# Odd output projection with both token tiles on each weight tile, three products placed in the attention stage, and another order of the local stage's sums

### Which function is being tuned?

```python
for l in range(2):
    h = rms_norm(x, norm_pre[l]); mem_n = rms_norm(mem, mem_norm[l])
    y = even_layer(h, mem_n, ...) if l % 2 == 0 else odd_layer(h, mem_n, ...)
    x = x + rms_norm(y, norm_post[l])

def even_layer(...):   # latent attention, local (window 128) attention, memory attention
    parts = split_cols(h @ w_in, EVEN_SPLITS)
    return concat([o_mla * silu(g_mla), o_swa * silu(g_swa), o_mem * silu(g_mem)]) @ w_out

def odd_layer(...):    # compressed + selected + window (512) attention, memory attention
    parts = split_cols(h @ w_in, ODD_SPLITS)
    return concat([o_nsa * silu(g_nsa), o_mem * silu(g_mem)]) @ w_out
```

### What was edited?

It has four parts. In the even input projection the local keys' job uses banks 4 and 5 instead of 2 and 3 and no longer waits for the first queries to be turned. In the local stage, four of the eight right sums move from the stage's beginning into the first job's VectorE step; the two left sums that were there move behind the second job, and the far and cross sums each move back. In the odd attention stage a last job of three products begins token tile 0, upper half, in bank 7. The odd output projection then goes through the weight tiles once, with both token tiles on each, in banks 6 and 7 and 0 and 1.

```diff
+                        if "heads_out" in job:
+                            pe.wait_ge(out_done, job["heads_out"])
...
-        row = lambda t: PS[:, 2 * t:2 * t + 2, :].rearrange("p b n -> p (b n)")
-        bank = lambda n: (4, 5, 6, 7, 0, 1)[n % 6]
+        row_banks = ((6, 7), (0, 1))
+        row = lambda t: PS[:, row_banks[t][0]:row_banks[t][1] + 1, :]
+        halves = lambda view: view.rearrange("p (b n) -> p b n", b=2)
+        bank = lambda n: (4, 5, 2, 3, 6, 7)[n % 6]
...
-                for t in range(2):
-                    for k in range(KT):
-                        if t == 0:
-                            pe.wait_ge(wo_in[k], 16 * len(row_runs(k)))
-                        for c in range(2):
-                            ins = nc.tensor.matmul(PS[:, 2 * t + c, :], oT[:, k, t * P:(t + 1) * P], wo(k)[:, c * HALF:(c + 1) * HALF],
+                for k in range(KT):
+                    pe.wait_ge(wo_in[k], 16 * len(row_runs(k)))
+                    for t in range(2):
+                        for c in range(1 if t == 0 and k < begun else 2):
+                            ins = nc.tensor.matmul(PS[:, row_banks[t][c], :], oT[:, k, t * P:(t + 1) * P], wo(k)[:, c * HALF:(c + 1) * HALF],
                                                    start=k == 0, stop=k == KT - 1)
-                    ins.then_inc(y_done, 1)
+                        if k == KT - 1:
+                            ins.then_inc(y_done, 1)
...
-    def local_keys(pe, b):
-        pe.wait_ge(first_turned, 2)
-        return project("feat", wsl[:, 0], b, None)
-    even_jobs.append((cols(we, (0, E_KSWA, P)), local_keys, copy_out(flat2(swk))))
+    even_jobs.append((cols(we, (0, E_KSWA, P)), "feat", copy_out(flat2(swk))))
-    even_banks = lambda n: {0: 0, 1: 2, 2: 4, 3: 6, 4: 0, 5: 2}.get(n - first_job, 2 * (n % 2))
+    even_banks = lambda n: {0: 0, 1: 2, 2: 4, 3: 6, 4: 0, 5: 4}.get(n - first_job, 2 * (n % 2))
...
+    def near_sums(js):
+        for j in js:
+            nc.vector.tensor_tensor(right_1[:, j, :], hT_12[:, j, :], hT_11[:, j, :], ALU.subtract)
+            nc.vector.drain()
+            nc.vector.tensor_tensor(right_2[:, j, :], hT_22[:, j, :], right_1[:, j, :], ALU.subtract).then_inc(right_made, 1)
+        return nc.vector.drain()
+
     def right_sums(dve):
-        for j in range(H):
-            nc.vector.tensor_tensor(right_1[:, j, :], hT_12[:, j, :], hT_11[:, j, :], ALU.subtract)
-            dve.drain()
-            nc.vector.tensor_tensor(right_2[:, j, :], hT_22[:, j, :], right_1[:, j, :], ALU.subtract).then_inc(right_made, 1)
-        dve.drain()
+        near_sums(range(H // 2))
...
-            after[0] += [far_sum(0), far_sum(1)]
-            after[1] += [far_sum(2), far_sum(3)]
-            after[2] += [cross_sum(0), cross_sum(1)]
+            own = block_sums(nc.vector, left_of(3, 1), left_sums)
+
+            def first_left():
+                nc.vector.wait_ge(left_made, 1)
+                own[2]()
+                return own[3]()
+            after[0] += [first_left]
+            after[1] += [far_sum(0), far_sum(1)]
+            after[2] += [far_sum(2), far_sum(3), cross_sum(0), cross_sum(1)]
             after[3] += [cross_sum(2), cross_sum(3)]
...
-            def rest_of_first(bank):
-                nc.vector.wait_ge(left_made, 1)
-                own[2]()
-                return own[3]()
-            p1["dve"], p1["dve_us"] = rest_of_first, 1.4
+            p1["dve"], p1["dve_us"] = lambda bank: near_sums(range(H // 2, H)), 2.8
...
-            p3["sums"], p7["sums"], p4["sums"] = (base,), (base, base + 1, base + 2), (base + 3, base + 4)
+            p3["sums"], p7["sums"], p4["sums"] = (base + 1,), (base + 1, base + 2, base + 3), (base + 3, base + 4)
...
+    ODD_BEGUN = 3
+    out_order = [b for b in nsa_plan["bursts"] if b["last"]]
+
+    def odd_begun(bank, m):
+        nc.tensor.wait_ge(odd_out["wo_in"][m], 16 * len(odd_rows(m)))
+        return nc.tensor.matmul(PS[:, bank, :], oT[:, m, 0:P], odd_wo(m)[:, HALF:D], start=m == 0, stop=False)
+    nsa_jobs.append(dict(name="begun", role=None, i=0, c=1, mm=ODD_BEGUN, us=WIDE_US, emit=odd_begun, end_by=nsa_plan["steps"] - 1, not_before=0,
+                         heads_out=1 + max(n for n, b in enumerate(out_order) if b["k"] == 0 and b["i"] < ODD_BEGUN)))
```

More of the change, by code:

```diff
@@ L1579, in _, with output_by_sevens @@
                 copy(QB - 1)
-    def output_by_sevens(tag, post_gain, x_src, out_dst, row_runs, wo, queue, left_sums, right_sums):
+    def output_by_sevens(tag, begun, post_gain, x_src, out_dst, row_runs, wo, queue, left_sums, right_sums):
         xt_w, y_w, g_w, sq_w = carve(2 * D, 4 * D, D, D)
@@ L1665, in _ @@
                         act.drain()
-                    nc.scalar.activation(sq_w, row(t), ACT.Square, accum_out=stat[:, t:t + 1]).then_inc(sq_done, 1)
+                    nc.scalar.activation(halves(sq_w), row(t), ACT.Square, accum_out=stat[:, t:t + 1]).then_inc(sq_done, 1)
                     root(t)
@@ L1737, in _ @@
                     mean(t)
-                    scale(yt[:, t, :], row(t), t, slice(0, D)).then_inc(scaled, 1)
+                    nc.vector.scalar_tensor_tensor(out=halves(yt[:, t, :]), in0=row(t), scalar=stat[:, t:t + 1], in1=halves(g_w),
+                                                   op0=ALU.mult, op1=ALU.mult).then_inc(scaled, 1)
                     add_skip(t)
@@ L2342, in trunk @@
         if at == 0:
-            own = block_sums(nc.vector, left_of(3, 1), left_sums)
-            def rest_of_first(bank):
-                nc.vector.wait_ge(left_made, 1)
-                own[2]()
-                return own[3]()
-            p1["dve"], p1["dve_us"] = rest_of_first, 1.4
+            p1["dve"], p1["dve_us"] = lambda bank: near_sums(range(H // 2, H)), 2.8
             p6["made"] = (left_made,)
             p6["emit"] = first_cross
-            p3["sums"], p7["sums"], p4["sums"] = (base,), (base, base + 1, base + 2), (base + 3, base + 4)
+            p3["sums"], p7["sums"], p4["sums"] = (base + 1,), (base + 1, base + 2, base + 3), (base + 3, base + 4)
         elif at == 1:
@@ L2759, in trunk @@
                     setup_pool=nsa_clear, stage_us=4.0)
-    output_by_sevens("o1", a["norm_post"][1], x1_dram, a["out"], odd_rows, odd_wo, odd_out, hT_t[:, 0:6 * SEQ],
+    output_by_sevens("o1", ODD_BEGUN, a["norm_post"][1], x1_dram, a["out"], odd_rows, odd_wo, odd_out, hT_t[:, 0:6 * SEQ],
                      (oT_t[:, 8 * SEQ:10 * SEQ], oT_t[:, 10 * SEQ:12 * SEQ], hT_t[:, 6 * SEQ:8 * SEQ], work[:, 13 * D:15 * D]))
```

### What did one profiled run look like?

How to read it: one execution, slowest core, us unless ns; L and a number is a source line. 1 busy time by engine, 2 the same in 40 slices (tenths; PEclk the granted TensorE clock), 3 DMA queues, 4 the chain that set the end, 5 groups by cost and what they waited for, 6 DMA issues and landing times. The chain is left out here.

```text
span 1595.5 us, 21574 instructions
## 1 busy us (share of the span) xinstructions
PE 1540.3 (97%) x7420; PEld 929.9 (58%) x7420; DVE 671.3 (42%) x1897; ACT 592.8 (37%) x1592; POOL 539.7 (34%) x509
## 2 busy tenths in 40 slices
PE   7999999999899999999999999999999999999998
PEld 6665555555455555554444488567667667667443
DVE  3453445343554444453443301235345345444634
ACT  5232445353433333332221212356456456456111
POOL 0011335254533332333000100456556456546400
PEclk9999999999999999999999999999999999999999
DMA  8510310100111111134111903110010010100322
GB/s 260 130 66 3 74 24 1 24 1 1 27 28 27 27 28 27 53 109 143 53 53 43 240 27 83 37 28 15 1 41 15 2 41 15 28 15 2 132 79 79
DMA packets 110725, 82.98 MB, mean 52 GB/s; under 512 B 51424, under 2 KB 99808, under 8 KB 110208
## 3 DMA queue, kind: packets, MB, share of 16 engines
q1 hardware_dynamic: 107920, 71.82, 16.4%
q0 software_dynamic: 2384, 9.08, 2.0%
q10 hardware_dynamic: 288, 0.49, 0.1%
HBM read 68.27 MB, written 11.01 MB: 50 GB/s over the span
## 5 line engine op out<-in xcount | busy, mean ns | idle before, releaser
L1093 POOL TENSOR_SCALAR work_odd<-work_odd 128x64 f32<-128x64 f32 (+8 forms) x224 | 260.5, 1177 | 199.4 <-DVE work_odd L1165 167.4
L1093 POOL TENSOR_SCALAR work<-work 128x256 f32<-128x256 f32 (+7 forms) x160 | 197.8, 1239 | 337.6 <-DVE work L1162 337.2
L776 PE MATMUL PS<-hT,w_slots 128*128 128x512 f32 x544 | 258.8, 594 | 4.3 <-DVE queries L2505 1.8
L1144 DVE CUSTOM_DVE_ANT_0 PS<-PS,work_odd 128x64 f32<-128x64 f32 (+4 forms) x192 | 105.3, 558 | 186.4 <-PE PS L992 176.4
L1054 ACT ACTIVATE work<-PS 128x256 f32<-128x256 f32 (+3 forms) x192 | 80.5, 433 | 253.0 <-PE PS L1020 252.6
L1054 ACT ACTIVATE work_odd<-PS 128x384 f32<-128x384 f32 (+3 forms) x228 | 99.6, 462 | 175.1 <-PE PS L1020 174.2
L992 PE MATMUL PS<-keys,queries 128*128 128x512 f32 (+4 forms) x512 | 138.7, 394 | 0.0
L1063 ACT ACTIVATE work_odd<-PS,work_odd 128x64 f32<-128x64 f32 (+8 forms) x224 | 123.7, 557 | 29.7 <-DVE work_odd L1144 27.9
L776 PEld LDWEIGHTS PS<-hT,w_slots 128*128 128x128 f32 x544 | 92.7, 191 | 65.5 <-issue 64.6
L992 PEld LDWEIGHTS PS<-keys,queries 128*128 128x128 f32 x512 | 84.1, 190 | 51.3 <-issue 39.4
L1063 ACT ACTIVATE work<-PS,work 128x257 f32<-128x257 f32 (+9 forms) x160 | 91.9, 574 | 50.7 <-DVE work L1153 27.8
(11 more groups left out here) (344 smaller groups left out, 2326.1 us busy)
## 6 DMA issues: line engine op xcount, KB each, us to landing
w_slots<-w_mem_kv SPq DMA_DIRECT2D x16, 512.0 KB, 4.3
w_slots<-w_in_odd SPq DMA_DIRECT2D x13, 512.0 KB, 4.6
w_slots<-w_in_even SPq DMA_DIRECT2D x12, 512.0 KB, 4.4
work<-x SPq DMA_DIRECT2D x8, 512.0 KB, 8.8
w_slots<-w_in_even SPq DMA_DIRECT2D x16, 256.0 KB, 4.6
work<-w_out_even SPq DMA_DIRECT2D x8, 512.0 KB, 6.5
work_odd<-x SPq DMA_DIRECT2D x8, 512.0 KB, 4.3
x_scratch<-work_odd SPq DMA_DIRECT2D x8, 512.0 KB, 2.9
```

Source lines behind the costliest of these rows:

```text
L776: return nc.tensor.matmul(PS[:, bank, :], w[:, m, :], hT[:, m, cut], start=m == 0, stop=m == KT - 1)
L1093: ins = nc.gpsimd.tensor_scalar(cut, cut, coef[:, p["col"]:p["col"] + 1], None, ALU.mult)
L1144: ins = nc.vector.tensor_tensor_reduce(out=lg, in0=lg, in1=u["tr"]["bias"](p), scale=1.0, scalar=3e38, op0=ALU.add, op1=ALU.min, accum_out=mn)
```

### What were the times without the change?

| | us |
|---|---|
| median of 3 runs | 1596.56 (1594.46 to 1596.62) |
| the profiled execution's own time | 1597.32 |
| its span | 1595.5 |
| PE busy | 1540.3 (97%) |
| DVE busy | 671.3 (42%) |
| ACT busy | 592.8 (37%) |
| POOL busy | 539.7 (34%) |
| mean granted TensorE clock | 0.996 of full speed |

### What happened to the run time?

Run time went down by 0.55%.

The changed kernel takes 1587.6 us (median of 5 runs, 1586.52 to 1588.75) against 1596.49 us (5 runs, 1594.46 to 1596.62): the ratio is 0.9945, with a 95% interval from 0.9933 to 0.9957, or 8.8 us less (6.9 to 10.7). On another chip the same pair gave 1589.2 against 1597.09 us (ratio 0.9950, 0.9937 to 0.9964).

The account below looks back on a forecast made before the run. The prediction took TensorE, busy 97% of the span, to bound the kernel. Its terms, 2.0 + 1.5 + 1.9 + 0.7 = 6.1 us, led from 1596.6 to about 1590.8, rounded to 1591.0 us; range 1588.0 to 1594.2.

Parts of the forecast that it names:

- The change can win only what TensorE stands idle: Whole kernel: gain limited to TensorE's idle time at the four places touched; no arithmetic is taken away.
- The wait of 2.03 us ahead of the local keys' products: Local keys, even input projection: wait for VectorE's turned first queries goes, as banks 4 and 5 emptied earlier; 2.0 us.
- The first exponential of the local stage comes 1.5 us forward: Local stage's start: four right sums and two left ones move later, bringing the exponential about 1.5 us forward.
- Some tenths: Local stage: far and cross sums come one job later, which may give back some tenths of a us.
- The three products begun in the attention stage cover 1.9 us of its waits: Odd attention's last units: three products of 0.86 us cover several waits, 3.0 us in sum; 1.9 us taken.
- The projection's wait of 0.72 us for weights vanishes: Odd projection: wait for the fifth weight tile goes, with three products in hand and 3.4 us per further tile; 0.7 us.
- No new wait from the later sum of token tile 0: Odd projection: first token tile's sum comes some 10 us later, its bank is wanted 13.7 us later; no new wait.
- The sum of 6.1 us: Whole kernel: 2.0 + 1.5 + 1.9 + 0.7 us, from 1596.6 to about 1590.8 us, rounded to 1591.0.

Follow-up runs that it names:

- the odd part: Only the three products begun in the odd attention and the odd projection's order changed, against the kernel before: 1594.33 us, ratio 0.9992 (0.9983 to 1.0001).

### Why the prediction came out too small

The direction was right and the size was not: 5.5 us were forecast, 8.8 us measured (6.9 to 10.7), and the time of 1587.6 us lies 0.4 us below the range. On a second chip the gain was 8.0 us (5.7 to 10.1). The main cause of the surplus is TensorE's clock. In this kernel the clock falls from 2.4 to 1.2 GHz at some of TensorE's own gaps, and each such fall cost 1.1 to 1.7 us more than the gap, once 2.7 us. The change shortens the two gaps that set it off most often. The proof is a kernel of before in which both gaps were filled at once with products that nobody reads, with no wait shortened. Its clock fell at neither place; its median was 1593.97 against 1597.09 us, and by the ratio it was 3.7 us faster (2.1 to 5.3).

Over the eight traces, the fall is found so:

| gap of TensorE | clock falls at it |
|---|---|
| 4.96 us at the local stage's start (four traces) | in 4 of 4 |
| the same place with the new order of sums, 2.01 us left (three traces) | in 0 of 3 |
| the same place filled, 0.67 us left (one trace) | in 0 of 1 |
| 2.03 us at the local keys (four traces) | in 3 of 4 |
| the same place with 0.66 us left (four traces, one of them filled) | in 0 of 4 |
| 1.37 us at the latent attention's start, in every trace | in 0 of 8 |
| 1.48 us at 303 us, in every trace | in 2 of 8 |
| 1.47 and 0.87 us at the odd attention's start, in every trace | in 2 of 8 |
| the short waits at the odd attention's end | in 4 of 8 |

The price comes from rows at both clocks. The latent attention's stretch takes 260.39 us with a fall and 258.75 without, and the keys' products 15.67 and 13.97 us. From the local stage's start to a fixed row at 630 us it is 210.77 us with the gap filled, and 211.90, 212.01, 212.14 and 213.48 us in the four traces with a fall.

The Trainium skill describes this under TensorE: Matmul & The Clock Gate, in "What's actually happening" and "HAM oscillation": half rate is the array's default state, activity releases it, and a kernel whose matmuls pause for data starts again at half rate. The traces here agree in that, with 0.66 of full speed in the 5 us that hold the 4.96 us gap's end, and they show it for gaps of 2.03 us too. The length of the gap alone does not decide: 2.01 us at the local stage never set it off. What TensorE did ahead of the two gaps differs, transposes at the keys and products of 128x512 at the local stage, and no run varied that.

All runs, and not the eight traces alone, can be asked through the mean granted clock, which every run lists. On the second chip it was 0.9938 before (13 runs), 0.9962 in the filled kernel (9) and 0.9964 in the changed one (5). A thousandth of it over 1595 us is 1.6 us where TensorE is busy. So, as an estimate, the clock gave the filled kernel 3.9 us (1.0 either way) and the changed one 4.2 us (1.4 either way).

Point by point:

- "The change can win only what TensorE stands idle": this is the step that failed. It left out what a gap costs behind its end. By the table's frequencies and the prices above, the two places alone are worth 3/4 of 1.7 us at the keys and 1.1 to 2.7 us, 1.6 in the mean, at the local stage, about 2.9 us together, as an estimate.
- The wait of 2.03 us ahead of the local keys' products, at the end of the even input projection, vanishes wholly: mis-sized. It is 0.67 us after, since the products also wait for ScalarE's copy of the job two before, which ends at 140.59 us. From the key's transposes to the next stage's start the traces give 18.46 us before and 17.12 after, 1.34 us. Alone, this part made the kernel 2.1 us faster (0.6 to 3.5), and its mean clock was the same within the noise (0.9948 against 0.9946).
- The first exponential of the local stage comes 1.5 us forward: right, 12.51 to 11.06 us into the stage. "Some tenths" given back by the later sums: right too, 0.5 us. To the row at 630 us it is 210.77 us with the gap filled and 209.81 with the new order, both at full clock, so 0.96 us is kept. Alone, this part made the kernel 2.7 us faster (1.3 to 4.1); its mean clock rose from 0.9946 to 0.9957, which is 1.8 us as an estimate, and with the 0.96 us makes up the 2.7.
- The three products begun in the attention stage cover 1.9 us of its waits: right. The attention's end grows by 0.73 us and the projection shrinks by 2.57, which is 1.84 us. Alone, the odd part gave 1.3 us (-0.2 to 2.7), which agrees.
- The projection's wait of 0.72 us for weights vanishes: this term was none of the change's. The old order shows no such wait in three other traces. In the new order without the begun products the projection up to its block products takes 29.24 us, and in the old order 29.24 us too where the clock falls at the same place. The wait was one execution's, as a wait of 0.70 us for weights at the even output projection was; together with what surrounds them they make about 1.9 us of the 9.7 us between the two first traces.
- No new wait from the later sum of token tile 0: right. From the first block product to the end it is 79.64 us in both.
- The sum of 6.1 us, taken from 1596.6, gives 1590.5 us and not 1590.8. Rounded up to 1591.0 it leaves 0.5 us for the later sums, by luck just what they took.

The terms that the rows support sum to 1.34 + 0.96 + 1.84 = 4.1 us, less than the 6.1 that the prediction summed. The clock's 2.9 us by the table, or 4.2 by the mean clocks, on top give 7.0 to 8.3 us, inside both measured intervals. That the forecast missed its range by only 0.4 us is luck: the forecast gain of 5.5 us has 1.4 us too much in its idle terms, which hid part of the 2.9 to 4.2 us that it left out.

### What carries over to other kernels?

Where TensorE is 97% busy, look at the granted clock in narrow windows at each of its gaps. The mean of one trace, 0.996, and the profile's line of 40 slices, all nines, don't show it, while single gaps cost 1.7 us more than their length; only means over many runs do (0.9938 and 0.9962). A gap that can't be closed can be filled with products that nobody reads: with two gaps filled this kernel was 0.23% faster. And a wait for a transfer of under a microsecond that stands in one trace needs a second trace before it goes into a sum.

### What did the runs show of the hardware?

- A gap of 2.03 us sent TensorE's clock to half in three of four traces, one of 2.01 us at another place in none of three, and one of 1.48 us in two of eight. A fall can also come without a gap: around 107 us there is no idle time in TensorE's rows, and still all eight traces have a stretch at half clock (0.53 to 0.75 in the window from 105 to 110 us). It begins within the last rows or up to 0.4 us behind the end of 16 matmuls of 32 rows by 384 columns, 5.44 us long in the trace of before; no run here varied them, so the cause stays open.
- The start differs from run to run with the landing of the first transfers: TensorE's second group of transposes waited 1.49 us in the first trace of before and 0.43 us in the first trace after, and the first weights' product began at 15.19 and 13.78 us.
